# Block 2's projection tiles from high and low rounded parts, with weights in halves of 256 columns

### What does this kernel compute?

```python
# experts (first block): each token's row is the gated sum of its TOP_K = 4 expert rows
y = jnp.zeros((T + 1, D), h.dtype).at[row_tok].add(row_gate[:, None].astype(h.dtype) * yb)
...
# second block, SEQ = 512, D_MODEL = 1024
h = rmsnorm_2(x, g_pre[layer]) * (1.0 + scale[:, None, :]) + shift[:, None, :]
proj = h @ w_in[layer]                       # 1024 x 3792
(qkv_a, z_a, b_a, a_a, q_b, ckv, z_b, iq, ik, iw) = jnp.split(proj, list(SPLIT_OFFSETS), axis=-1)
o_a = gated_deltanet(qkv_a, z_a, b_a, a_a, ...)   # starts with a causal conv of qkv_a (1536 columns)
o_b = dsa_sparse_attention(q_b, ckv, iq, ik, iw, g_kv[layer], w_uv[layer], rel_bias, z_b)
```

### Which lines change?

Conv, q_b and z tiles (24 of the 29) are made from rounded parts: ScalarE rounds each weight half and hT to fp32r, GpSimd subtracts to make the low parts, and a tile is 24 matmuls of three products. Weights come in halves of 256 columns, three of them loaded during the experts instead of two groups of 512. Some buffers move (iqT to z_b's place, the bias rows to z_a's). At the experts' end, the sums of the tensor rows come after the bias and last-row sums, and row 12 takes the place of row 7 in the list of rows that TensorE adds.

```diff
-BY_TENSOR = (7, 10, 11, 14, 15)
+BY_TENSOR = (10, 11, 12, 14, 15)
...
             expert_bias(2)
             expert_bias(3)
-            for t in range(T):
-                for c in range(2):
-                    last_rows(2 * t + c)
-                if 1 <= t < T - 1:
-                    expert_bias(2 * t + 2)
-                    expert_bias(2 * t + 3)
-                if t == T - 2:
-                    pe_turned(nc, pe, m, "", 0)
+            for n in range(4):
+                last_rows(n)
+            for n in range(4, 2 * T):
+                expert_bias(n)
+            for n in range(4, 2 * T):
+                last_rows(n)
+            result_rows(2)
+            pe_turned(nc, pe, m, "", 0)
+            result_rows(3)
             pe_turned(nc, pe, m, "", 1)
             pe_turned(nc, pe, m, "", 2)
...
 def load_columns(sp, a, m, n):
-    dst = m["ring"][:, (n % 3) * 4096:(n % 3 + 1) * 4096].rearrange("p (k n) -> p k n", k=KT)
-    return sp.dma_start(dst, a["w_in_2"][0, :, GROUPS2[n]:GROUPS2[n] + 512].rearrange("(k p) n -> p k n", p=P))
+    at = GROUPS2[n // 2] + 256 * (n % 2)
+    dst = m["ring"][:, (n % 3) * 2048:(n % 3 + 1) * 2048].rearrange("p (k n) -> p k n", k=KT)
+    return sp.dma_start(dst, a["w_in_2"][0, :, at:at + 256].rearrange("(k p) n -> p k n", p=P))
...
+    halves = [ring[:, at:at + 2048].rearrange("p (k n) -> p k n", k=KT) for at in range(0, 3 * 2048, 2048)]
+    w_lo = [split(f"w_lo{n}", "ring", 2048 * n) for n in range(3)]
+    w_hi = [split(f"w_hi{n}", "ring", 2048 * (3 + n)) for n in range(2)]
...
+    def tiles_before(n):
+        return 2 * n if n <= 2 else 2 * n + 1
...
+            def next_half(n):
+                sp.wait_ge(sig("tile_done"), tiles_before(n - 2))
                 load_columns(sp, a, m, n).then_inc(sig(f"slot_loaded{n % 3}"), 16)
...
+            def make_lo(n):
+                pool.wait_ge(sig("w_hi_ready"), n - 1)
+                nc.gpsimd.tensor_tensor(w_lo[n % 3], halves[n % 3], w_hi[n % 2].bitcast(F32), ALU.subtract).then_inc(sig("w_lo_ready"), 1)
+            make_lo(2)
+            make_lo(3)
+            pool.wait_ge(sig("small_done"), 2)
+            for n in range(2):
+                pool.wait_ge(sig("hT_hi_ready"), n + 1)
+                nc.gpsimd.tensor_tensor(hT_lo[n], hT[:, 4 * n:4 * n + 4, :], hT_hi[n].bitcast(F32), ALU.subtract).then_inc(sig("hT_lo_ready"), 1)
+            for n in range(4, 10):
+                make_lo(n)
             pool.wait_ge(sig("qk_var_ready"), 1)
             nc.gpsimd.tensor_tensor(qk_scale, qk_var, half.unsqueeze(2).broadcast_to([P, T, 8]), ALU.pow).then_inc(sig("qk_root"), 1)
+            for n in range(10, 2 * len(GROUPS2)):
+                make_lo(n)
...
+            def make_hi(n):
+                act.wait_ge(sig(f"slot_loaded{n % 3}"), 16 * (n // 3 + 1))
+                if n >= 4:
+                    act.wait_ge(sig("tile_done"), tiles_before(n - 1))
+                A.activation(w_hi[n % 2], halves[n % 3], ACT.Copy).then_inc(sig("w_hi_ready"), 1)
...
                 A.activation(taps[:, n % 2, 3:S + 3], bank[(5 + n) % 2][:], ACT.Copy).then_inc(sig("tile_read"), 1)
+                if n % 2 == 0 and n:
+                    make_hi(3 + n // 2)
                 tail_of(n)
...
                 A.activation(dst, bank[i % 2][:], ACT.Copy).then_inc(sig("tile_read"), 1)
+                if n % 2 == 0 and 9 + n // 2 < 2 * len(GROUPS2):
+                    make_hi(9 + n // 2)
...
+            def split_tile(n, c):
+                i = 2 * n + 1 + c
+                pe.wait_ge(sig("w_lo_ready"), n - 1)
+                pe.wait_ge(sig("hT_lo_ready"), 2)
+                pe.wait_ge(sig("tile_read"), i - 1)
+                o = slice(c * P, (c + 1) * P)
+                for k in range(KT):
+                    for w, h in ((w_hi[n % 2], hT_hi), (w_lo[n % 3], hT_hi), (w_hi[n % 2], hT_lo)):
+                        ins = M.matmul(bank[i % 2][:], w[:, k, o], h[k // 4][:, k % 4, :], start=(k == 0 and h is hT_hi and w is w_hi[n % 2]), stop=(k == KT - 1 and h is hT_lo))
+                ins.then_inc(sig("tile_done"), 1)
...
-            for gr in range(3):
-                for c in group(1 + gr, 5 + 4 * gr):
-                    n = 4 * gr + c
-                    if 1 <= n <= 8:
-                        qk_sum(n - 1)
-            for gr in range(3):
-                for c in group(4 + gr, 17 + 4 * gr):
-                    pass
-                if gr == 0:
+            for n in range(12):
+                split_tile(2 + n // 2, n % 2)
+                if 1 <= n <= 8:
+                    qk_sum(n - 1)
+            for n in range(12):
+                split_tile(8 + n // 2, n % 2)
+                if n == 3:
```

More of the change, by code:

```diff
@@ L1289, in _ @@
                 sp.wait_ge(sig(f"result_loaded{n}"), 16)
-            for n in range(2):
-                for c in (8 + 2 * n, 9 + 2 * n):
-                    wait_lo(sp, E, c)
+            for n in range(3):
+                wait_lo(sp, E, 8 + n)
                 load_columns(sp, a, m, n).then_inc(sig(f"slot_loaded{n}"), 16)
@@ L1583, in last_rows, with result_rows @@
                 pe.wait_ge(sig("y_ready"), E + 2)
+                alone = not [r for r in BY_TENSOR if r // TOPK == t]
+                ins = nc.tensor.matmul(bank[SUM_BANKS[n]][:], f["hot_gateT"][:, t, :], y[:, c * 512:(c + 1) * 512], start=False, stop=alone, skip_group_check=True)
+                if alone:
+                    ins.then_inc(sig("last_summed"), 1)
+            def result_rows(t):
                 rows = [r for r in BY_TENSOR if r // TOPK == t]
-                ins = nc.tensor.matmul(bank[SUM_BANKS[n]][:], f["hot_gateT"][:, t, :], y[:, c * 512:(c + 1) * 512], start=False, stop=not rows, skip_group_check=True)
+                pe.wait_ge(sig("diag_ready"), 1)
                 for r in rows:
[L1587 to L1591, removed]
+                    pe.wait_ge(sig(f"result_loaded{r}"), 16)
+                    for c in range(2):
+                        ins = nc.tensor.matmul(bank[SUM_BANKS[2 * t + c]][:], f["gate_diag"][:, BY_TENSOR.index(r), :], m["results"][r % 8][:, c * 512:(c + 1) * 512], start=False, stop=(r == rows[-1]), skip_group_check=True)
+                        if r == rows[-1]:
+                            ins.then_inc(sig("last_summed"), 1)
             expert_bias(2)
             expert_bias(3)
-            for t in range(T):
-                for c in range(2):
-                    last_rows(2 * t + c)
-                if 1 <= t < T - 1:
-                    expert_bias(2 * t + 2)
-                    expert_bias(2 * t + 3)
-                if t == T - 2:
-                    pe_turned(nc, pe, m, "", 0)
+            for n in range(4):
[7 more added lines that the diff above has]
+            result_rows(3)
             pe_turned(nc, pe, m, "", 1)
@@ L1891, in extra_sync @@
         wait_all_else(sp, m)
-        for q in range(2):
+        for q in range(3):
             sp.wait_ge(sig(f"slot_loaded{q}"), 16)
@@ L1902, in extra_sync @@
         sp.wait_ge(sig("X_down_done"), n + 1)
-        for q in range(2):
+        for q in range(3):
             load_columns(sp, a, m, q).then_inc(sig("X_slots_loaded"), 16)
-        sp.wait_ge(sig("X_slots_loaded"), 32)
+        sp.wait_ge(sig("X_slots_loaded"), 48)
 def extra_pool(nc, pool, m, n):
@@ L2074, in second_block, with split @@
     negmask = con(m, "negmask", P)
-    front = Place(ring, 0, 3 * 4096)
-    slots = [front.take(KT, 512) for _ in range(3)]
+    def split(name, where, at):
+        return m["rounded"](name, where, at, 2048).rearrange("p (k n) -> p k n", n=2048 // KT)
+    halves = [ring[:, at:at + 2048].rearrange("p (k n) -> p k n", k=KT) for at in range(0, 3 * 2048, 2048)]
+    w_lo = [split(f"w_lo{n}", "ring", 2048 * n) for n in range(3)]
+    w_hi = [split(f"w_hi{n}", "ring", 2048 * (3 + n)) for n in range(2)]
     front = Place(ring, 0, 3 * 4096)
@@ L2090, in second_block @@
     qkvT = back.take(12, S)
-    iqT = back.take(4, S)
     back = Place(ring, 4 * 4096 + 12 * S, RING)
@@ L2098, in second_block @@
     keep = Place(rest, m["first_free"], REST)
-    keep.take(4 * D)
+    keep.take(4 * D + 8)
     w_small = keep.take(KT, 208)
@@ L2104, in second_block @@
     z_a, z_b = keep.take(HA, S), keep.take(HB, S)
-    over_rows = Place(rest, m["first_free"], m["first_free"] + 4 * D)
-    q_bT, oT = over_rows.take(HB, S), over_rows.take(HA, S)
+    iqT = z_b
+    over_rows = Place(rest, m["first_free"], m["first_free"] + 4 * D + 8)
+    q_bT = over_rows.take(HB, S)
+    over_rows.align()
+    hT_hi = [part.rearrange("p (k n) -> p k n", k=4) for part in (m["rounded"]("hT_hi0", "rest", over_rows.at, 2048), m["rounded"]("hT_hi1", "ring", RING - 2048, 2048))]
+    hT_lo = [m["rounded"](f"hT_lo{n}", "ring", 3 * 4096 + 2048 * n, 2048).rearrange("p (k n) -> p k n", k=4) for n in range(2)]
     ikT, ckvT, ckv = keep.take(S), keep.take(S), keep.take(T, P)
@@ L2125, in second_block @@
```

(42 more changed lines are left out.)

### What did one profiled run look like?

One profiled execution on the slowest core, in us unless ns is written; L12 is line 12 of the kernel. 1 busy time (PEld: TensorE's weight loads), 2 busy tenths in 40 slices (PEclk: granted clock), 3 DMA queues, 4 the chain that ended last, 5 costly groups with the idle time before them and its releaser, 6 DMA issues. The chain is left out here.

```text
span 2031.3 us, 24218 instructions
## 1 busy us (share of the span) xinstructions
PE 1906.9 (94%) x8305; PEld 1374.0 (68%) x8306; DVE 1506.3 (74%) x1743; ACT 1078.4 (53%) x1116; POOL 196.1 (10%) x198
## 2 busy tenths in 40 slices
PE   6978978999999999999999999999988999977998
PEld 3346456887777777777777777777753454457983
DVE  4146767999999988989999999998972466557632
ACT  4233415777777777767777777777733321122310
POOL 0030310000100000000000000000430001004310
PEclk9988969999999999999999999999998799987999
DMA  6201836999999999999999999999874212001001
GB/s 207 77 6 40 323 127 262 371 360 385 357 370 383 360 354 372 354 370 373 357 380 357 377 377 365 379 375 341 334 280 134 79 42 83 0 1 63 1 22 42
DMA packets 94724, 499.70 MB, mean 246 GB/s; under 512 B 18498, under 2 KB 20783, under 8 KB 44403
## 3 DMA queue, kind: packets, MB, share of 16 engines
q1 hardware_dynamic: 87618, 473.37, 60.5%
q0 software_dynamic: 7056, 25.69, 3.6%
HBM read 478.57 MB, written 20.46 MB: 246 GB/s over the span
## 5 line engine op out<-in xcount | busy, mean ns | idle before, releaser
L1620 DVE TENSOR_TENSOR part<-ring,part 128x2048 fp32r<-128x2048 f32 x380 | 859.9, 2294 | 109.0 <-ACT part L1349 108.2
L1349 ACT ACTIVATE part<-ring 128x2048 fp32r<-128x2048 f32 x380 | 728.8, 1921 | 332.2 <-DMA ring<-in_w_gate_up 189.9
L1478 PE MATMUL bank<-part,xT_hi 128*128 128x512 f32 x2048 | 536.9, 404 | 18.1 <-DVE xT_lo L1651 13.2
L1478 PEld LDWEIGHTS bank<-part,xT_hi 128*128 128x128 f32 x2048 | 382.7, 190 | 114.0 <-issue 27.8
L1489 PE MATMUL bank<-part,actT_hi 128*128 128x512 f32 x1024 | 280.4, 395 | 2.0 <-DVE part L1620 1.1
L1478 PE MATMUL bank<-part,xT_lo 128*128 128x512 f32 x1024 | 280.8, 396 | 0.0
L1478 PEld LDWEIGHTS bank<-part,xT_lo 128*128 128x128 f32 x1024 | 194.0, 189 | 45.9
L1489 PEld LDWEIGHTS bank<-part,actT_hi 128*128 128x128 f32 x1024 | 190.1, 188 | 44.2 <-issue 1.5
L2427 PE MATMUL bank<-ring 128*128 128x512 f32 x448 | 198.4, 603 | 4.0 <-PEq L166 4.0
L2427 PEld LDWEIGHTS bank<-ring 128*128 128x128 f32 x448 | 85.7, 193 | 109.9 <-issue 109.9
L1489 PE MATMUL bank<-part,actT_lo 128*128 128x512 f32 x512 | 159.4, 392 | 0.0
(11 more groups left out here) (445 smaller groups left out, 2137.6 us busy)
## 6 DMA issues: line engine op xcount, KB each, us to landing
ring<-in_w_gate_up SPq DMA_DIRECT2D x256, 1024.0 KB, 6.8
ring<-in_w_down SPq DMA_DIRECT2D x128, 1024.0 KB, 7.0
expert_rows<-rest SPq DMA_DIRECT2D x31, 512.0 KB, 7.7
ring<-in_w_in SPq DMA_DIRECT2D x7, 2048.0 KB, 9.0
rest<-in_w_ada SPq DMA_DIRECT2D x8, 1536.0 KB, 6.5
ring<-in_w_out SPq DMA_DIRECT2D x16, 512.0 KB, 5.3
ring<-in_w_in SPq DMA_DIRECT2D x8, 464.0 KB, 6.8
rest<-in_x SPq DMA_DIRECT2D x4, 512.0 KB, 5.9
```

The costliest lines, as they stand in the source:

```text
L1349: nc.scalar.activation(hi[part(i, c)], raw(c), ACT.Copy).then_inc(sig("hi_ready"), counts)
L1478: ins = nc.tensor.matmul(bank[g][:], rows[:, c, :], w[:, g * 512:(g + 1) * 512], start=first, stop=last, skip_group_check=True)
L1620: V.tensor_tensor(lo[part(i, c)], raw(c), hi[part(i, c)].bitcast(F32), ALU.subtract).then_inc(sig("lo_ready"), counts)
```

### How fast was the old version?

| what | value |
|---|---|
| median of 3 runs | 2033.64 us (2022.72 to 2035.71) |
| the profiled execution: its time, its span | 2033.2 us, 2031.3 us |
| mean granted clock of TensorE | 0.962 |
| busy share of TensorE, VectorE, ScalarE, GpSimd | 94%, 74%, 53%, 10% |
| 1650 to 1700 us (conv tiles): busy of 50 us, TensorE, VectorE, ScalarE, GpSimd | 50.00, 33.88, 11.13, 5.42 |
| 1750 to 1800 us (z tiles): the same | 49.47, 33.94, 12.32, 0.00 |

### What was predicted before the run?

TensorE was taken to set block 2's pace; about 31 us over 24 tiles, limited by rounding and subtraction to 15 us (conv) plus 6 us (q_b and z), 21 us in all, gave 2012 us, range 1999 to 2027.

### Faster or slower?

Change in run time: +1.0%.

The changed kernel takes 2052.05 us (median of 8 runs, 2044.0 to 2056.27) where the kernel before takes 2033.81 us (8 runs): a ratio of 1.0100, 95% interval 1.0081 to 1.0119. It is slower by 1%; the forecast was 2012 us, with a range of 1999 to 2027.

What follows compares the result with a forecast made beforehand.

Steps and rivals of the forecast that it cites:

- A split tile: Block 2's 24 changed tiles: 24 rounded products at about 237 ns, 5.7 us a tile, 1.2 to 1.3 us less.
- ScalarE's rounding: Each half of two tiles: one ScalarE rounding of 128x2048, 1.92 us, after the read of the half before's first tile.
- GpSimd's subtraction: Each half of two tiles: one GpSimd subtraction, estimated at 4.4 us from four times 1.11 us.
- the late part: q_b and z tiles: TensorE stalls to about 12.8 us a half for 13.9, a gain of 6 us.
- the conv part: Conv tiles: TensorE just covers rounding and subtraction, about 13 us a half for 15.5, a gain of 15 us.
- the sum: Whole kernel: 15 us from the conv tiles plus 6 us from q_b and z, 21 us in all.
- The new tail of the experts: End of the experts: the changed order of sums there was counted as nothing.
- the smaller early loads: Weight loads during the experts: their smaller size was counted as nothing.
- The strongest way to a slow result: GpSimd's subtraction takes 7 us beside busy VectorE; every half 15.4 us, conv gains nothing, late tiles lose 6 us: 2039 us.

### Why was the prediction wrong?

The main cause of the 1% loss is that VectorE stands still while GpSimd subtracts. Each of the GpSimd subtractions of 128x2048, 4.6 us long, holds the first scalar-tensor-tensor or tensor-scalar instruction that VectorE issues beside it until it is over. Three runs show it. With four such subtractions added to the kernel before, whose results nobody uses, the kernel took 2048.1 us, 16 us more, and the index scores alone went from 26.4 to 42.4 us. With the changed kernel's low parts made on VectorE instead, it took 2020.0 us instead of 2052.1, and was faster than the kernel before by 0.64% (interval 0.42 to 0.86%). With each GpSimd subtraction cut into four, VectorE's waits shrank to about a piece and the kernel took 2031.05 us, though the low parts came later.

Step by step:

- A split tile was to take 5.7 us instead of 6.97. Right: 5.55 us for 24 products where nothing waits.
- ScalarE's rounding was put at 1.92 us and GpSimd's subtraction at 4.4 us. Nearly right: 1.91 and 4.62 us.
- In the late part (q_b and z tiles) a half, that is two tiles, was to take 12.8 us. Right for its last halves: the subtractions there start at 1768.53, 1781.48 and 1794.40 us, 12.9 to 13.0 us apart. But over the whole late part 6 us were to be gained and 0.9 were, 86.0 to 85.1 us: the z tiles gained 5.2, and the q_b tiles, with two waits for low parts and two tiles at a lower clock, took 31.8 us instead of 27.5.
- In the conv part a half was to take 13 us, with GpSimd's work running beside VectorE's at no cost to VectorE. This step failed. The subtractions there start at 1651.10, 1671.02, 1689.37 and 1709.10 us: 18 to 20 us a half, more than the 15.5 us of the kernel before. Beside each of these four one conv instruction lasts 4.96 us instead of 0.76. ScalarE squares the conv output behind it, and TensorE, which sums these squares ahead of the next half's tile, waits for them four times, 12.7 us in all. The twelve conv tiles went from 91.4 to 98.6 us, where 15 us were to be gained.
- The index scores were not in the sum at all. The four early subtractions that run beside them, two for weights and two for hT, stand in none of its terms. They cost 15.9 us.
- The new tail of the experts and the smaller early loads were counted as nothing. Single executions do not settle it: the first projection tile started at 1537.7, 1532.2 and 1528.9 us in three kernels with the new tail, and at 1541.8, 1535.1 and 1535.1 us in three with the old one.
- The strongest way to a slow result named the right pair of engines and the wrong one of them to wait: GpSimd was to take 7 us beside a busy VectorE. GpSimd kept its 4.6 us and VectorE took 4.96 us for 0.76. Its sum does not add up either: six late halves of 15.4 us instead of 13.94 lose 8.8 us, not 6, which makes 2042 us and not 2039.

The sum, then: TensorE's tiles did become cheaper, but the tile stretch went from 177.4 to 183.7 us and the index scores from 26.4 to 42.3 us. With the low parts on VectorE these are 163.7 and 29.3 us. Part of this is TensorE's clock, which the sum left out: in the tile stretch the mean granted clock was 0.99 before, 0.91 in the changed kernel and 0.97 with the low parts on VectorE. After a wait of 1.70 us at 1640 us the products soon follow each other at 0.43 us, which is the lower of the clock's two levels, and from 1645 us on at 0.23 us, the upper one. In the changed kernel seven of the 24 tiles ran in part at the lower level. They took 6.54 to 8.61 us from their first product to their last, where the others took 5.70 to 5.80: some 13 us more together. Each but the first came right behind a wait of TensorE, 1.70 to 3.7 us long. With the low parts on VectorE three tiles did, some 5 us. So of the 20.0 us that the tiles got back there, about 8 are tiles that no longer ran at the lower level; the rest are shorter waits.

The Trainium skill has the rule behind VectorE's waits, in the page "SBUF — State Buffer", section "Who interferes with whom": "A DVE instruction with two SBUF inputs contends with a GpSimd instruction that reads SBUF", and the one that comes second waits for the whole instruction. The traces agree: 4.5 us for 0.49 beside subtractions, unchanged beside memsets, which read nothing, and 1.3 us when the subtraction was cut into four. The same section counts tensor-scalar among the operations that can take both port pairs; the trace agrees, 4.83 us for 0.49.

One instruction of the kernel before does not fit, and there the trace decides. Between the conv tiles GpSimd raises 128x32 elements to a power, with two inputs in SBUF, and VectorE runs through beside it:

```profile
1690.73 5.42 POOL L2208 TENSOR_TENSOR rest<-rest 128x32 f32<-128x32 f32 x1 [100.00 <-DVE rest L2816]
...
1692.35 0.49 DVE L2804 TENSOR_SCALAR ring<-rest 128x512 f32<-128x512 f32 x1 [1.70 <-ACT rest L2320]
...
1692.87 2.33 DVE L2806 SCALAR_TENSOR_TENSOR ring<-rest,ring 128x512 f32<-128x512 f32 x3
```

The tensor-scalar instruction and the three conv instructions keep their 0.49 and 0.75 us inside its 5.42 us. Why this one does not hold VectorE and the subtractions do is not shown: no run varies it.

The kernel before had also shown the wait itself, on a small scale. Its timeline in a later stage, where GpSimd multiplies 128x512 elements and VectorE scales 128x128 of them:

```profile
1854.18 0.29 DVE L2909 TENSOR_SCALAR rest<-rest 128x128 f32<-128x128 f32 x1
...
1861.96 1.09 POOL L2221 TENSOR_TENSOR ring<-ring,rest 128x512 f32<-128x512 f32 x1 [1.06 <-PE bank L2560]
...
1862.08 1.06 DVE L2909 TENSOR_SCALAR rest<-rest 128x128 f32<-128x128 f32 x1
```

Alone the VectorE instruction takes 0.29 us. Issued 0.12 us after a GpSimd instruction of 1.09 us, it takes 1.06 us and ends with it, 0.09 us later. A forecast that reads this scales the wait with the length of the GpSimd instruction: four times as long for 128x2048, on every subtraction that meets such a VectorE instruction.

### What carries over to other kernels?

Before work is moved to an idle GpSimd, look at which VectorE instructions will run beside it: here those with two inputs in SBUF and tensor-scalar forms waited for the whole of a GpSimd subtraction, while the MAX8 and MATCH_REPLACE8 rounds ran through. A long GpSimd instruction is not enough by itself, as the power and the memsets show. Look in the trace for a VectorE form whose longest instance ends where a GpSimd instruction ends; its excess, scaled to the new instruction's length, belongs in the sum. If the work must stay on GpSimd, cut it into short instructions (here this gave back 21 us of the 2052); if VectorE does it in half the time, as here in 2.29 us against 4.62 us, even a busy VectorE can come out ahead.

### What did the runs show of the hardware that was not expected?

- The wait is for one whole instruction, not a shared rate: 4.54 us per index instruction beside subtractions of 128x2048, 1.31 us beside pieces of 128x512, 0.49 us alone.
- Not every GpSimd instruction with two inputs in SBUF holds VectorE: beside a power of 128x32, 5.42 us long, conv instructions kept 0.75 us.
- Writing alone does not hold the two-input instructions: beside eight memsets of 128x2048 (14.95 us together) those of 0.49 us kept 0.48 to 0.49 us. A tensor-scalar instruction was held there too, 1.83 us for 0.42, seen once.
- It works the other way as well: four pieces of a GpSimd subtraction take 4.99 us with no VectorE instruction beside them and 6.03 us with held ones let in between, against 4.62 us in one instruction.
- Work moved onto the busier engine lowered its busy time: VectorE's fell from 135.3 to 129.7 us in the tile stretch when it took over GpSimd's subtractions, because the waits of its other instructions had been counted as busy.
